# GpSimd's norm weight and bias of the first combine, held behind TensorE's products

### What does this kernel compute?

```python
ffn = hierarchical_moe(h, ...)                      # layer 0
h = layer_norm(ALPHA * h + ffn, ln_g[0, 1], ln_b[0, 1])
# layer 1, shortconv_mixer(h, w_in, conv_w, w_out)
u = h @ w_in
bg, cg, v = u[..., :1024], u[..., 1024:2048], u[..., 2048:]
zc = causal_depthwise_conv(cg * v, conv_w)          # 3 taps
mixed = (bg * zc) @ w_out
h = layer_norm(ALPHA * h + mixed, ln_g[1, 0], ln_b[1, 0])
...
return h[:, N_META:]
```

### Which lines change?

GpSimd's weight and bias for the fifth tile are dropped. For each of the four others, the multiply waits until TensorE has finished pair 2t+1 (counted from 0) and the add until it has finished pair 2t+2, so that in each pair from the second's end on one GpSimd operation is let go. The order of the tiles (0, 1, 2, 3) stays.

```diff
-            if k[0] not in (2, 4):
+            if k[0] not in (2, 4) and k != (3, 4):
                 LN_DONE[k] = len(LN_DONE) + 1
...
-            def affine(l, t):
+            def affine(l, t, behind=()):
...
                 pool.wait_ge(turned, 2 * TURNED[(l + 1, 3 if l == 3 else t)] + 2)
+                for n in behind[:1]:
+                    pool.wait_ge(seven_done, n)
                 mark(pool.tensor_tensor(x, x, lnp[0:r, 0, :], ALU.mult))
                 settle()
+                for n in behind[1:]:
+                    pool.wait_ge(seven_done, n)
                 pool.tensor_tensor(x, x, lnp[0:r, 1, :], ALU.add).then_inc(ln_done, 1)
...
-                    for t in order:
-                        affine(3, t)
+                    for t in range(NT):
+                        affine(3, t, (SEVEN * (2 * t + 2), SEVEN * (2 * t + 3)))
```

### Where does the old version spend its time?

One profiled execution on the slowest core, in us unless ns is written; L12 is line 12 of the kernel. 1 busy time (PEld: TensorE's weight loads), 2 busy tenths in 40 slices (PEclk: granted clock), 3 DMA queues, 4 the chain that ended last, 5 costly groups with the idle time before them and its releaser, 6 DMA issues. The chain is left out here.

```text
span 2290.5 us, 28945 instructions
## 1 busy us (share of the span) xinstructions
PE 2110.5 (92%) x11706; PEld 1231.5 (54%) x11706; DVE 770.6 (34%) x1670; ACT 537.1 (23%) x1229; POOL 262.8 (11%) x268
## 2 busy tenths in 40 slices
PE   7999999999999999969999899958997899989995
PEld 3456744434445687445555454547864555545552
DVE  2154325343555445452111011158646211110113
ACT  1123220033663145112212111130001212112112
POOL 0000000210101311101111111013000111111102
PEclk9999998999999999969999999979998899999998
DMA  9414342222012222159999999980233999999995
GB/s 354 145 65 166 119 150 92 78 106 74 1 39 77 92 77 78 26 218 395 425 423 423 423 423 419 412 304 19 111 120 145 372 421 423 424 422 423 423 424 206
DMA packets 101225, 545.97 MB, mean 238 GB/s; under 512 B 13424, under 2 KB 27545, under 8 KB 67146
## 3 DMA queue, kind: packets, MB, share of 16 engines
q1 hardware_dynamic: 82016, 506.22, 54.8%
q0 software_dynamic: 18592, 37.46, 4.7%
q10 hardware_dynamic: 474, 0.33, 0.1%
HBM read 538.86 MB, written 28.94 MB: 248 GB/s over the span
## 5 line engine op out<-in xcount | busy, mean ns | idle before, releaser
L820 PE MATMUL ps<-arena,ring 128*128 128x512 f32 (+8 forms) x1632 | 466.4, 445 | 9.0 <-DVE arena L2395 2.2
L820 PEld LDWEIGHTS ps<-arena,ring 128*128 128x128 f32 x1632 | 295.2, 193 | 170.1 <-issue 135.3
L1349 PE MATMUL ps<-ring,arena 128*64 128x256 f32 x3296 | 375.2, 384 | 5.6 <-ACT arena L1835 3.2
L1349 PEld LDWEIGHTS ps<-ring,arena 128*64 128x64 f32 x3296 | 234.0, 138 | 126.8 <-issue 4.1
L911 PE MATMUL ps<-ring,arena 128*128 128x512 f32 x528 | 233.0, 597 | 2.1 <-DVE arena L2223 1.2
L1362 PE MATMUL ps<-ring,arena 128*64 128x512 f32 x880 | 206.3, 612 | 25.4 <-DMA ring<-in_moe_w_down_dram 25.4
L2501 DVE SCALAR_TENSOR_TENSOR arena<-arena,ps 128x256 f32<-128x256 f32 x78 | 32.8, 421 | 564.6 <-ACT arena L1845 564.6
L1349 PE MATMUL ps<-arena 128*64 128x256 f32 x1696 | 192.6, 381 | 0.0
L2863 POOL DMA_INDIRECT assignment_rows<-arena x78 | 81.4, 1043 | 796.0 <-ACT arena L1851 756.8
L911 PEld LDWEIGHTS ps<-ring,arena 128*128 128x128 f32 x528 | 99.1, 191 | 122.9 <-issue 122.0
L1349 PEld LDWEIGHTS ps<-arena 128*64 128x64 f32 x1696 | 119.4, 137 | 60.5
(11 more groups left out here) (356 smaller groups left out, 2023.6 us busy)
## 6 DMA issues: line engine op xcount, KB each, us to landing
ring<-in_moe_w_down_dram SPq DMA_DIRECT2D x45, 2048.0 KB, 27.3
ring<-in_moe_w_up_dram SPq DMA_DIRECT2D x44, 2048.0 KB, 29.7
ring<-in_moe_w_gate_dram SPq DMA_DIRECT2D x43, 2048.0 KB, 25.2
arena<-in_moe_w_gate_dram SPq DMA_DIRECT2D x21, 2048.0 KB, 7.9
arena<-in_moe_w_up_dram SPq DMA_DIRECT2D x20, 2048.0 KB, 26.4
arena<-in_moe_w_down_dram SPq DMA_DIRECT2D x19, 2048.0 KB, 26.8
ring<-in_ada_w_dram SPq DMA_DIRECT2D x12, 2048.0 KB, 14.0
ring<-in_a_w_in_dram SPq DMA_DIRECT2D x12, 1536.0 KB, 11.8
```

The costliest lines, as they stand in the source:

```text
L820: ins = pe.matmul(dst, w, m, start=i == 0, stop=i == len(pairs) - 1)
L1349: ins = pe.matmul(ps[CAP * i:CAP * (i + 1), bank_, 256 * j:256 * (j + 1)], rows_t[:, k, :], w[:, k, 256 * i:256 * (i + 1)], start=k == 0, ...
```

### What were the times without the change?

| what | before |
|---|---|
| time, median of 3 runs | 2289.98 us (2288.48 to 2291.49) |
| profiled execution: time; its span | 2292.39 us; 2290.5 us |
| TensorE busy in the span | 2110.5 us (92%) |
| VectorE, GpSimd busy in the span | 770.6 us (34%), 262.8 us (11%) |
| TensorE busy, 1550 to 1560 us; 1560 to 1566 us; 1566 to 1580 us | 10.00; 0.25; 11.66 us |
| granted TensorE clock in these three | 1.00; 0.96; 0.77 |
| the same from 1580 to 1600 us | 20.00 us busy, clock 1.00 |
| GpSimd busy, 1550 to 1560 us; 1560 to 1566 us; 1580 to 1700 us | 9.77; 5.84; 0.00 us |
| wait of SyncE's queue for VectorE's choice of experts (L2449), before the second expert stream | 14.8 us |
| DMA from 1850 to 2100 us | 423 GB/s |

### What did the forecast say?

TensorE was taken to set the pace where the change acts, except at the second pair. Idle time of 8.1 us plus 2.0 us of slow matmuls gave a gain of 10.1 us and 2280.0 us, range 2276.5 to 2284.5.

### Faster or slower?

The edit saved 0.52% of the run time.

With the change the kernel takes 2280.23 us, the median of 8 executions (2274.91 to 2285.65), against 2291.28 us before in the same session (2288.26 to 2296.85). The ratio is 0.9948, 95% interval 0.9934 to 0.9963. That is 11.0 us less by the medians, and 8.5 to 15.1 us less by the interval (0.0037 x 2291.28 and 0.0066 x 2291.28). The profiled execution of after took 2285.54 us with a span of 2283.6 us, one of the slower of its eight; so the stage is also compared by itself, counted from a fixed point in it.

The account below looks back on a forecast made before the run.

Parts of the forecast that it names:

- The idle time: TensorE's wait for VectorE's sums at the second pair: all 8.1 us goes, VectorE reaching its sums some 19 us earlier.
- The clock: The 24 matmuls behind the second pair's pause: 7.42 us at granted clock 0.77 against 5.38 one pair later; 2.0 us back.
- The new place costs nothing: Eight GpSimd operations, one a pair, each cost VectorE about 2.0 us, absorbed in its 3.5 us a pair of waits; counted nothing.
- The strongest way to the other side: Absorbed delay in a chain TensorE waits on: 2.0 us in eight pairs, 16 us, ending about 2296 us; slower: chance 0.02.
- The fifth tile off the path: The fifth tile's two GpSimd operations, dropped by the change, were claimed to be off the path; no size given.
- The residual's rows ready: At the residual after the pairs: rows are ready, as GpSimd's last add follows the ninth of eleven pairs; no size given.
- The gain passes to the end: After the stage: the choice of experts follows it and holds back the weight stream, so the gain reaches the end unchanged.

### Why was the prediction right, and where its sizes were off?

The prediction said 2280.0 us (2276.5 to 2284.5), faster; measured were 2280.23 us, with a gain of 11.0 us where 10.1 us were forecast. That the two times lie within 0.3 us is luck: the forecast was taken from a median of 2289.98 us for the kernel before, the median beside the result was 2291.28 us, and that the gain came out larger made up for it, while executions of one kernel spread over 10 us. What bears the prediction out is the stage.

**Main cause.** GpSimd's ten weight-and-bias operations ran back to back beside VectorE's preparation of the mixer's pairs and held VectorE up for 17.7 us, more than its lead over TensorE, so that TensorE stood still for 8.09 us at the second pair. With the fifth tile's two operations dropped and the other eight moved behind that point this wait is absent from the trace, and the stage from the last tile's turn to the first output matmul is 142.79 instead of 153.09 us long. With the operations left in the early place but two of the ten dropped, the wait was 3.92 us.

**The idle time: right, with a slip in its working.** 8.1 us forecast, 8.09 us gone. VectorE was expected at its sums about 19 us earlier, but the parts named for it (6 us on the token sums, 5 on the first convolution, 6 on the weight sums and the rest) add up to 17; counted from the last tile's turn it reached the first of them after 1551.46 - 1537.68 = 13.78 us instead of 1567.87 - 1536.44 = 31.43 us, 17.7 us earlier. Its four token sums alone took 4.9 us in place of 11.9 us. The lead explains why 17.7 us of delay made 8.1 us of idle time: with the change the first sum is done at about 1551.46 + 0.42 = 1551.88, and TensorE begins at 1561.33 the product that had to wait for it in the kernel before, so VectorE is about 9.4 us ahead, and 17.7 - 9.4 = 8.3 us is left for TensorE to wait.

**How GpSimd delays VectorE.** A VectorE instruction that reads two SBUF operands did not end before GpSimd's operation did: it took 2.72 us in place of 0.69 us. The scaling that opens the first convolution (128x512), which reads one SBUF tensor and a column of scalars from SBUF, took 1.87 us in place of 0.49 us, so it is not only instructions with two full tensors that are held up. The seven sums with a PSUM operand took 3.23 us beside GpSimd and 3.24 us without it. The Trainium skill, page "SBUF — State Buffer", section "SBUF: two separate sides", describes a port pair that VectorE and GpSimd share as "an exclusive lock, not a bandwidth split", held for a whole instruction, and taken by a VectorE instruction with two SBUF inputs against a GpSimd instruction that reads SBUF. The 2.72 us and the unchanged 3.23 us agree with it.

**The clock: right.** 2.0 us were expected back from the slow matmuls behind the pause; the same 24 matmuls went from 7.42 to 5.38 us. A finer cut of the trace of before shows the granted clock. Columns are the stretch, its length, busy time and instructions of TensorE, its weight loads, VectorE, ScalarE and GpSimd, then the clock, the DMA share and GB/s:

```profile
1566.00:1568.30 2.30, 0.00 (x0) 0.00 (x0) 2.25 (x3) 0.00 (x0) 1.80 (x3) 0.50 0.07 9
1568.30:1572.00 3.70, 3.66 (x9) 2.92 (x10) 3.37 (x8) 0.00 (x0) 0.00 (x0) 0.50 0.87 276
1572.00:1576.00 4.00, 4.00 (x19) 3.49 (x18) 3.84 (x6) 0.00 (x0) 0.00 (x0) 0.96 0.01 4
```

0.50 is the lower of the two levels, 1.2 GHz: it fell while TensorE stood idle, and 9 matmuls were done in 3.7 us where 19 were done in the next 4.0. In after the clock is 1.00 over the whole stretch. The size goes with the pause but not in proportion: after a pause of 3.92 us (two of the ten operations dropped) the 24 matmuls took 7.16 us; after one of 1.62 us (eight operations in a burst behind the second pair) they took 5.48 us, with the clock at 1.00 throughout. The stage gained 10.30 us: 8.09 of waiting, 2.04 in these matmuls, and 0.17 more. Nearly all of that last term is the way the pause is counted: without one, the next matmul starts 0.16 us before the profile's end of the last (1554.38 + 7.11 = 1561.49 against 1561.33), and the 8.09 us are counted from that end.

**The new place costs nothing: right, its size slightly off.** Forecast were 2.0 us of VectorE's time for each of eight operations, absorbed in its waits for TensorE. With the eight operations in their new places but cut to two columns VectorE's two kinds of products took 14.4 us less, 1.8 us an operation, its waits for TensorE were 45.7 instead of 31.8 us, and the stage stayed at 142.79 us. The strongest way to the other side, 2.0 us a pair in TensorE's chain, thus had no share. The slack is not unlimited: with all eight operations in a burst behind the second pair TensorE waited 1.62 us once.

**The fifth tile off the path: right for the change.** With its two operations kept and the rest held back the stage was 142.79 us too. Alone, with the rest left early, dropping them takes 4.43 us off the stage.

**The residual's rows ready: right.** GpSimd's last add with the change ended at 1655.42 + 2.35 = 1657.77, 22.7 us before the first output matmul (1680.47), whose results the residual adds to.

**The gain passes to the end: borne out only within the scatter.** The median fell by 11.0 us, the stage by 10.30, and SyncE's queue waited 14.8 us for the choice of experts in both. But from the first output matmul to the end of the span, the profiled executions took 600.97 us before and 603.13 us after, with the same instructions; the kernel with the fifth tile kept, whose schedule there is that of the change, took 601.51 us. In the profile of after the first 64 gate matmuls of the second expert stage took 10.12 us, in that of before 8.56 us, and with the fifth tile kept 8.72 us, so the 10.12 us need not come from the change. Ahead of the stage, too, where these kernels run the same instructions, the last tile's turn began at 1536.44 us in before, 1537.68 us in after and 1532.00 us with the fifth tile kept. Single executions scatter by microseconds outside the stage; a microsecond or two of the 11.0 cannot be assigned. The kernel with only the fifth tile dropped and the one with the eight in a burst had 4.4 and 8.4 us off the stage, but only 1.1 and 4.9 us off their medians, and whether more than scatter lies in that was not settled.

### What carries over to other kernels?

When an engine off the critical path is idle by share, ask at which moment it works: GpSimd was 11% busy here and still cost 10 us, because its ten operations fell together into the one stretch where their 17.7 us of delay exceeded VectorE's lead of about 9.4 us. Count what the victim loses for each overlapping operation (1.8 to 2.1 us here), not how long the intruder runs (2.3 to 3.2 us). Work that is needed late can be tied to the pacing engine's own counter, one operation to a period in which the victim has at least that much slack (here 2.9 us a pair even with the operations in place); and a wait of several microseconds on TensorE is priced with the slow matmuls behind it.

### What did the runs show of the hardware that was not expected?

- GpSimd is held up too: its 128x1024 operation took 2.35 us when it met no waiting VectorE instruction at its start, 2.67 us when back to back against VectorE's 128x512 instructions, and up to 3.22 us against those of 1028 elements. The two engines took turns, one operation each.
- A GpSimd operation on 16 partitions costs as much as one on 128: 2.34 us for 16x1024 and 2.35 us for 128x1024. So the meta tokens' two operations, with an eighth of the rows, are no cheaper than a full tile's two; with them dropped alone TensorE's wait fell by 4.17 us.
- The clock of TensorE did not fall in a pause of 1.62 us (1.00 throughout). After the pause of 3.92 us it read 0.79 over the next 8 us.
